# A two-layer decoder trunk with 32 experts: one weight transfer per expert, no cast copies in the first layer, and another order on ScalarE

## The diff under test

The host lays an expert's w1, w3 and w2 beside each other in one float32 row per partition, and an expert's load or gather is one transfer of 3 MB in place of three of 1 MB. The first layer casts no expert to memory: all its 32 experts are loaded as casts. The second layer's 8 stay. The key, value and query weights are cast straight to their buffers by GpSimd's queue at the end of the first expert stage, at the places where SyncE fetched them. ScalarE copies a tile's logits after the second half of the next tile's z, not before it.

```diff
-CVT = ([5 + (27 * i + 13) // 9 for i in range(9)], [5 + (27 * i + 13) // 8 for i in range(8)])
+CVT = ([], [5 + (27 * i + 13) // 8 for i in range(8)])
...
-    w13_d = din("w13", [2, NEXP * 256, 4096])
-    w2_d = din("w2", [2, NEXP * 128, 4096])
+    wex_d = din("wexp", [2 * NEXP * 128, 12288])
...
                 if i > 0:
                     turn_out(i - 1)
-                    logits_out(i - 1)
                 if l == 0 and i + 1 < len(tiles):
                     norm_out(i + 1, (1,))
+                if i > 0:
+                    logits_out(i - 1)
...
-            for c in range(3):
-                dst = WEX[l][s][:, c * 4096:(c + 1) * 4096]
-                if SOURCE[l][i] == 'cast':
-                    pool.dma_start(out=dst, in_=third(l, e, c)).then_inc(d_wp[s], 16)
-                else:
-                    src, nr = (w13_f, 2 * NEXP * 256) if c < 2 else (w2_f, 2 * NEXP * 128)
-                    pool.indirect_dma_start(out=dst, out_offset=None, in_=src, in_offset=bass.IndirectOffsetOnAxis(ap=R[l]["widx"][:, c, e:e + 1], axis=0),
-                                            bounds_check=limits[nr - 1], oob_is_err=False).then_inc(d_wp[s], 16)
+            if SOURCE[l][i] == 'cast':
+                pool.dma_start(out=WEX[l][s][:, :], in_=expert(l, e)).then_inc(d_wp[s], 16)
+            else:
+                pool.indirect_dma_start(out=WEX[l][s][:, :], out_offset=None, in_=wex_d[:, :], in_offset=bass.IndirectOffsetOnAxis(ap=R[l]["widx"][:, e:e + 1], axis=0),
+                                        bounds_check=limits[2 * NEXP * 128 - 1], oob_is_err=False).then_inc(d_wp[s], 16)
+
+        def load_qkv(i):
+            last = NE[0] - NSLOT
+            if i == last:
+                pool.dma_start(out=wkv[:].rearrange("p k m -> p (k m)"), in_=wkv_d[:, :]).then_inc(d_wkv, 16)
+            for q in {last + 1: (2,), last + 2: (3,), last + 4: (0, 1)}.get(i, ()):
+                pool.dma_start(out=wqr[q][:].rearrange("p k m -> p (k m)"), in_=wq_d[:, 8192 * q:8192 * (q + 1)]).then_inc(r_wq.sem(q), 16)
...
                 load_expert(l, i + NSLOT)
+                if l == 0 and i >= NE[0] - NSLOT:
+                    pool.wait_ge(p_y.sem, p_y.at[0, i, 3])
+                    load_qkv(i)
...
         for i in range(NT[0]):
+            pool.wait_ge(p_proj.sem, p_proj.at[0, i, 0])
             if todo:
                 keep(0, *todo.pop(0))
-            keep_q(i)
         prefetch(0)
```

More of the change, by code:

```diff
@@ L40 @@
 AHEAD = 5
-CVT = ([5 + (27 * i + 13) // 9 for i in range(9)], [5 + (27 * i + 13) // 8 for i in range(8)])
+CVT = ([], [5 + (27 * i + 13) // 8 for i in range(8)])
 NY = 4
-CONV_CASTS = 18
 XTILES = [(0, 128), (128, 176)] + [(176 + 128 * k, 304 + 128 * k) for k in range(8)]
@@ L123, in build @@
     wout_d = din("wout", [128, NJ * D])
-    w13_d = din("w13", [2, NEXP * 256, 4096])
-    w2_d = din("w2", [2, NEXP * 128, 4096])
-    w13_f = w13_d.rearrange("l r m -> (l r) m")
-    w2_f = w2_d.rearrange("l r m -> (l r) m")
+    wex_d = din("wexp", [2 * NEXP * 128, 12288])
     wr_d = din("wr", [2, 128, NJ * 36])
@@ L139, in build @@
     ysc = [dtmp(f"ysc{i}", [2 * ROWS[i], D]) for i in range(2)]
-    wbf = [dtmp(f"wbf{i}", [len(CVT[i]) * 128, 12288], BF16) for i in range(2)]
-    wbq = dtmp("wbq", [128, NJ * 2560], BF16)
+    wbf = [dtmp(f"wbf{i}", [max(1, len(CVT[i])) * 128, 12288], BF16) for i in range(2)]
     bdr = dtmp("bdr", [3, NBIAS], BF16)
@@ L259, in build @@
         for name, shape, dt in (
-                ("gate", [128, nti], F32), ("itok", [128, nti], U32), ("idst", [128, nti], U32), ("widx", [128, 3, nov], U32),
+                ("gate", [128, nti], F32), ("itok", [128, nti], U32), ("idst", [128, nti], U32), ("widx", [128, nov], U32),
                 ("fd", [128, nti], F32), ("ft", [128, nti], F32), ("END", None, None), ("gk", [128, 2, nt], F32), ("gmax", [128, nt], F32), ("gd", [128, nt, 4], F32), ("gexp", [128, nt, 4], F32),
@@ L359, in by_phase, with expert @@
         return rows.rearrange("(t f) d -> f t d", f=4)
[L361 to L364, removed]
+    def expert(l, e):
+        return wex_d[(l * NEXP + e) * 128:(l * NEXP + e + 1) * 128, :]
     sem = nc.alloc_semaphore
@@ L392, in build @@
             s = i % NSLOT
-            h, n = (d_ws[s], 16) if SOURCE[l][i] == 'kept' else (d_wp[s], 48)
+            h, n = (d_ws[s], 16) if SOURCE[l][i] == 'kept' else (d_wp[s], 16)
             got[h] = got.get(h, 0) + n
             weights_in[l, i] = (h, got[h])
[L398 to L403, removed]
+    cast_no = {k: n for n, k in enumerate((l, k, c) for l in range(2) for k in range(len(CVT[l])) for c in range(3))}
     JG = [(j, g) for j in range(NJ) for g in range(4)]
@@ L1319, in route @@
             dve.wait_ge(vc.sem, vc.up())
-            for h in range(2):
-                dve.tensor_scalar(out=r["widx"][:, h, :], in0=wrow[:], scalar1=2.0, scalar2=float(h), op0=ALU.mult, op1=ALU.add)
-            dve.tensor_copy(out=r["widx"][:, 2, :], in_=wrow[:]).then_inc(v_rt.sem, 1)
+            dve.tensor_copy(out=r["widx"][:], in_=wrow[:]).then_inc(v_rt.sem, 1)
             dve.wait_ge(p_rt.sem, p_rt.at[l, 'tab'])
@@ L1506, in gpsimd_program @@
         for n in sorted({ROWS[l] - 1 for l in range(2)} | {2 * ROWS[l] - 1 for l in range(2)} |
-                        {2 * NEXP * 256 - 1, 2 * NEXP * 128 - 1}):
+                        {2 * NEXP * 128 - 1}):
             reg = pool.alloc_register(f"bnd{n}")
@@ L1517, in load_x, with keep @@
             pool.dma_start(out=xs[i % 3][0:b - a, :], in_=by_phase(xe_d[a:b, :])).then_inc(r_xs.sem(i), 16)
[L1519 to L1529, removed]
+        def keep(l, k, c, deep=2):
+            n = cast_no[l, k, c]
+            if n >= deep:
+                pool.wait_ge(*r_cv.of(n - deep))
+            pool.dma_start(out=wbf[l][k * 128:(k + 1) * 128, c * 4096:(c + 1) * 4096], in_=expert(l, CVT[l][k])[:, c * 4096:(c + 1) * 4096]).then_inc(r_cv.sem(n), 16)
         def load_expert(l, i):
@@ L1612, in gpsimd_program @@
                 load_w(j + 1)
[L1613 to L1616, removed]
+            if j >= 2 and j % 3 and todo:
+                keep(0, *todo.pop(0), deep=1)
             if j == 2:
@@ L1707, in kept @@
             for c in range(3):
-                sp.wait_ge(*r_cv.of(cast_no['e', l, k, c]))
+                sp.wait_ge(*r_cv.of(cast_no[l, k, c]))
             sp.dma_start(out=WEX[l][s][:, :], in_=wbf[l][k * 128:(k + 1) * 128, :]).then_inc(d_ws[s], 16)
@@ L1722, in load_h @@
             sp.dma_start(out=cqh[i % 2][0:n, :], in_=hres[0][a:a + n, :]).then_inc(r_ch.sem(i), 16)
[L1724 to L1727, removed]
         last = NE[0] - NSLOT
[L1730 to L1737, removed]
         for i in (7, 8, 9):
             sp.wait_ge(*r_hr.of(hr_no[0, i]))
+        sp.wait_ge(p_y.sem, p_y.at[0, last + 2, 3])
         load_h(0)
@@ L1743, in sync_program @@
         sp.wait_ge(p_y.sem, p_y.at[0, last + 4, 3])
-        load_wq(0)
-        load_wq(1)
         for i in range(NY):
@@ L1864, in prepare @@
     w3 = f('expert_w3').reshape(2, NEXP, NJ, 128, 256)
-    w13 = np.concatenate([w1, w3], 4)
-    shared['w13'] = np.ascontiguousarray(w13.transpose(0, 1, 3, 2, 4)).reshape(2, NEXP * 256, 4096)
-    del w13, w1, w3
     w2 = f('expert_w2').reshape(2, NEXP, 2, 128, D)
-    shared['w2'] = np.ascontiguousarray(w2.transpose(0, 1, 3, 2, 4)).reshape(2, NEXP * 128, 4096)
+    wexp = np.empty((2, NEXP, 128, 12288), np.float32)
+    v = wexp[..., 0:8192].reshape(2, NEXP, 128, NJ, 512)
+    v[..., 0:256] = w1.transpose(0, 1, 3, 2, 4)
+    v[..., 256:512] = w3.transpose(0, 1, 3, 2, 4)
+    wexp[..., 0:8192] = v.reshape(2, NEXP, 128, 8192)
+    wexp[..., 8192:12288] = w2.transpose(0, 1, 3, 2, 4).reshape(2, NEXP, 128, 4096)
+    shared['wexp'] = wexp.reshape(2 * NEXP * 128, 12288)
+    del w1, w2, w3, v
     wr = np.concatenate([f('router_group_w'), f('router_expert_w')], -1)
```

## The program it belongs to

```python
for layer in range(2):
    if layer == 0:
        # h @ w_in (2048 x 4096), GLU, causal depthwise conv of width 31, LayerNorm, silu, @ w_out
        mix = conformer_conv(h, ...)
    else:
        q = rope_partial(h @ w_q + b_q, pos)             # 2048 x 2048
        mix = swa_with_sinks(q, k_sh, v_sh, sinks) @ w_o + b_o
    h = layer_norm(ALPHA * h + mix, ...)
    ffn = hier_moe(h, ...)      # top-1 of 4 groups, top-2 of its 8 experts
    h = layer_norm(ALPHA * h + ffn, ...)
    if layer == 0:
        k_sh = rope_partial(h @ w_k + b_k, pos); v_sh = h @ w_v + b_v
# one expert, D = 2048, F = 256:
#   (silu(x @ w1) * (x @ w3) * gate) @ w2
```

## The kernel as it stood

| what | value |
|---|---|
| time, median of 3 runs | 2768.5 us (2765.62 to 2821.06) |
| profiled execution | 2782.53 us; span 2781.4 us, granted clock 0.817 |
| busy: TensorE, VectorE, ScalarE, GpSimd | 1803.1, 1094.8, 913.6, 439.3 us |
| first expert matmul of layer 1 of 2; the last slot's scatter ends its chain piece from | 796.0 us; 1413.6 us |
| token gather that the first expert slot waited for, from | 782.9 us |
| moved by the transfer engines | 503.20 MB, mean 181 GB/s |
| chain that ended last: wait for expert weights | 20% of the span |

### Profiler output for the unedited kernel

The page is one execution under the profiler, slowest core; times in us unless marked ns, Lnnn a source line. Parts: engine busy times, 40 slices in busy tenths (PEclk is TensorE's granted clock), DMA queues, the critical chain, the costliest instruction groups (busy, mean ns, idle before and its releaser), DMA issues.

```text
span 2781.4 us, 40653 instructions; the slowest of 8 cores (2729.6 to 2781.4 us)
## 1 busy us (share of the span) xinstructions
PE 1803.1 (65%) x15825; PEld 1229.1 (44%) x15825; DVE 1094.8 (39%) x1580; ACT 913.6 (33%) x1288; POOL 439.3 (16%) x541
## 2 busy tenths in 40 slices
PE   1999996888653366656626897779944656466510
PEld 1777673344343355545512333335543545354410
DVE  0666552655441122222235563545451122122259
ACT  1588776445211122222212334532211222122200
POOL 1000000000031233332200000000022232333200
PEclk8999997999776688888967997569967788788865
DMA  8399999996599999999964758779579999999967
GB/s 118 52 137 138 139 137 148 152 158 176 119 193 196 208 219 209 214 210 212 245 241 171 214 151 130 126 131 201 180 145 189 225 202 210 205 208 201 211 244 269
DMA packets 103564, 503.20 MB, mean 181 GB/s; under 512 B 44025, under 2 KB 44153, under 8 KB 52450
## 3 DMA queue, kind: packets, MB, share of 16 engines
q0 software_dynamic: 79984, 311.42, 65.4%
q1 hardware_dynamic: 23394, 189.18, 20.1%
HBM read 906.09 MB, written 209.43 MB: 401 GB/s over the span
## 4 chain that ended last, share of the span: by engine, by line
PE 43%; DMA 29%; another core or an unknown queue 8%; DVE 7%; issue 6%; ACT 6%; POOL 1%; DVEq 0%; ACTq 0%; SPq 0%; POOLq 0%
DMA wex<-w 20%; PE ps L625 10%; PE ps L683 7%; PE ps L724 6%; PE ps L545 4%; PE ps L547 4%; DMA wsl<-win 3%; PE ps L694 3%; DMA xg<-hrow,g_itok 2%; DMA xs<-xe 2%; PE ps L594 2%; PE ps L526 2%; ACT z L892 1%; PE ps L585 1%
## 5 line engine op out<-in xcount | busy, mean ns | idle before, releaser
L683 PE MATMUL ps<-xT,wex 128*128 128x128 bf16 x6208 | 426.7, 238 | 402.9 <-DMA wex<-w 363.9
L683 PEld LDWEIGHTS ps<-xT,wex 128*128 128x128 bf16 x6208 | 416.2, 108 | 438.8 <-issue 426.4
L1351 DVE TENSOR_TENSOR hid<-ps,sa 128x256 bf16<-128x256 f32 x97 | 41.2, 425 | 836.4 <-ACT sa L958 799.1
L958 ACT ACTIVATE sa<-ps 128x256 f32<-128x256 f32 x97 | 37.2, 383 | 814.1 <-PE ps L683 716.3
L694 PE MATMUL ps<-wex,hid 128*128 128x512 bf16 x776 | 193.6, 394 | 95.3 <-DVE hid L1351 80.8
L855 ACT ACTIVATE z<-ps,cf_sb 32x300 bf16<-32x300 f32 x256 | 236.0, 922 | 32.9 <-PE ps L526 30.4
L1593 POOL DMA_INDIRECT ysc<-y,g_idst x97 | 99.0, 1021 | 793.8 <-DVE y L1359 763.7
L1098 DVE SCALAR_TENSOR_TENSOR Y<-ps,cf_sb,fs 32x300 bf16<-32x300 f32 x256 | 134.8, 527 | 132.1 <-ACT fs L869 128.9
L1359 DVE TENSOR_SCALAR y<-ps,g_gate 128x512 f32<-128x512 f32 x194 | 144.2, 749 | 73.8 <-PE ps L694 64.4
L625 PE MATMUL ps<-wout,z 128*128 128x512 bf16 (+1 forms) x640 | 163.4, 414 | 0.0
L965 ACT ACTIVATE y<-ps,g_gate 128x512 f32<-128x512 f32 x194 | 131.3, 687 | 63.1 <-PE ps L694 59.4
(11 more groups left out here) (213 smaller groups left out, 2535.4 us busy)
## 6 DMA issues: line engine op xcount, KB each, us to landing
wex<-w POOLq DMA_DIRECT2D x141, 1024.0 KB
wbf<-w POOLq DMA_DIRECT2D x51, 1024.0 KB, 22.2
wex<-wbf SPq DMA_DIRECT2D x17, 3072.0 KB, 21.4
hres<-rt SPq DMA_DIRECT2D x17, 1024.0 KB, 14.0
wsl<-win POOLq DMA_DIRECT2D x16, 1024.0 KB, 19.0
rt<-xe SPq DMA_DIRECT2D x9, 1024.0 KB, 21.4
cq_h<-hres SPq DMA_DIRECT2D x9, 1024.0 KB, 9.0
cq_ya<-ysc SPq DMA_DIRECT2D x9, 1024.0 KB, 7.2
```

Source lines behind the costliest of these rows:

```text
L683: m = pe.matmul(PH_[:, c:c + 128], lhsT=w13[:, kc, c:c + 128], rhs=xt[:, kc, :], start=(kc == 0), stop=(kc == NJ - 1))
```

## Measured

Slower: a run takes 2.8% more time than it did.

| what | before | after |
|---|---|---|
| time, median | 2774.24 us (4 runs) | 2849.32 us (4 runs) |
| ratio after to before | | 1.0279, interval 1.0241 to 1.0317 |
| profiled execution, span | 2781.4 us | 2846.8 us |

The change made the kernel 2.8% slower. The experiments ran on two other chips: the first four on one where the kernel before took 2803.26 us, the last four on one where it took 2777.93 us. Where stages of different chips are compared, the text says so. In some executions one die, or both, had a lower granted clock and took some per cent longer; the ratios and the times of the experiments leave these out, and the stages of the first experiment are read on core 0, whose die was not held back.

The account below looks back on a forecast made before the run. The prediction took the transfer engines to bound the first expert stage, about 631 us of the span, where the change costs time. Its terms, +82 - 45 - 33 - 20 + 8 = -8 us, gave 2760 us, range 2695 to 2835.

Parts of the forecast that it names:

- The price of the lost copies: First expert stage: nine experts lose their cast copy at 9.1 us each, +82 us in a stage that is full.
- the longer transfer: Both expert stages: 3 MB transfers cast a few per cent cheaper on some 56 cast experts of 18 us, -45 us.
- the query weights: End of the first expert stage: they come as casts at half the rate, mostly beside the first tiles' sums, +8 us.
- ScalarE's order: First layer's projection: z's second half ahead of the logits removes a 3.7 us TensorE wait nine times, -33 us.
- The convolution: Convolution: casts to memory keep the transfer engines full and slow TensorE; with part of them gone, -20 us.
- The prediction's other case: Expert stages: a longer transfer casts no faster, so 45 us come back and the time is about 2805 us.

Follow-up runs that it names:

- the first four: Changed kernel with experts' copies back, 2801.67 us; query weights' copies back, 2848.53; three 1 MB transfers, 2859.55; kernel before with ScalarE's new order, 2791.25 and 2784.42.
- the last four: Changed kernel with nine expert loads left out, 2686.52 us; with ScalarE's old order, 2892.13; with both kinds of copies back, 2788.93; unaltered, 2851.33.
- the first experiment: The changed kernel with the nine cast copies of the first layer's experts put back: 2801.67 us, one run.

## Afterwards

### Why the prediction was wrong

The prediction was 2760 us, about no change; the measured time was 2849.32 us against 2774.24, slower by 2.8%, and outside the range of 2695 to 2835 us.

The main cause is the loss of cast copies ahead of a stage whose transfer engines are full. Nine experts and 10.5 MB of query weights had been cast to memory in stages bound by TensorE and fetched as bf16; now they are cast in, or right behind, the first expert stage. With both kinds of copies put back, and all else as changed, the kernel took 2788.93 us in place of 2851.33, and the stretch from the fifth expert slot to the first key matmul 607 us in place of 734.

Term by term, on the slowest core of the two profiles:

| stretch | forecast | measured | from the profiles |
|---|---|---|---|
| start to first projection matmul | -20 | -10 | 469.6 to 459.2 |
| first projection | -33 | -42 | 255.6 to 213.9 |
| its end to the fifth expert slot | 0 | +4 | 121.5 to 125.3 |
| fifth to last expert slot | +82, less a part of 45 | +88 | 556.6 to 644.2 |
| last slot to first key matmul | +8 | +32 | 51.7 to 84.1 |
| keys, queries, attention, second projection | 0 | +5 | 622.3 to 627.7 |
| second expert stage | the rest of -45 | -14 | 583.8 to 569.9 |
| last sums and norm | 0 | +2 | 120.3 to 122.5 |
| sum | -8 | +65 | 2781.4 to 2846.8 |

Between the -8 us of the forecast and the +65 us of the profiles lie 73 us. The two expert stages hold half of them: together they were to cost 37 us more and cost 74 us more. The stretch behind the last slot holds 24.

- The price of the lost copies was right in mechanism and near in size. It was taken from the two queues' rates, 18.4 us for a cast of 3.15 MB and 9.3 us for a plain fetch. With the nine loads left out altogether the first expert stage, from the fifth slot to the last, fell by 166 us, 18.5 us a cast. With the experts' copies back it was 560.2 us in place of 648.7, 9.8 us an expert; with the query weights' copies back as well 551.5, 10.8 us an expert. So a fetch costs 7.7 to 8.7 us there, and the forecast difference of 9.1 us was about 1 us short.
- The step that failed most is that the longer transfer would save 45 us on 56 cast experts. It was drawn from 159 GB/s in one stretch with 2 MB casts against 137 in another with 1 MB casts, which differ in where they write and in what else runs. Measured with three 1 MB transfers in the otherwise changed kernel: one transfer saves 5 us in the first expert stage, no more than the chips of the two profiles differ by, and 7 to 17 in the second, by the profile that it is set against. It costs 8 us from the last projection matmul to the first expert matmul (79.4 against 71.8) and about 5 us ahead of the second expert stage, as small stores land later beside it: 45.9 us after issue in place of 21.8. The spans were 9 us apart, not 45.
- The second step that failed is that the query weights would come mostly beside the first sums for +8 us. The sums wait for the last scatter and for the norm's gains, and these landed beside the casts 29 us and 25 us after issue, where it was 14 and 9. The stretch behind the last slot was 84.1 us where it was to be 60. With the query weights' copies alone put back it was 51.0 us, as before; with three 1 MB transfers an expert it stayed at 83.6 us, so it is these casts and not the experts' longer transfers. The copies took 34 us off this stretch when the experts are casts (84.9 to 51.0) and 31 us when the experts' copies are back (85.9 to 55.3). The slots ahead of it took 20 us longer in the first case and 9 us less in the second, both across chips that differ by some 5 us; why the fetches cost time there in the first case is open.
- ScalarE's order was read rightly, as a wait of 3.7 us in each of nine tiles, and was worth more: with the old order in the changed kernel the time was 2892.13 us in place of 2851.33, and the projection 256 us in place of 214. Of these 42 us 28 are waits of TensorE. The other 14, which the prediction did not have, are its matmuls' busy time, 216.4 us with the old order and 202.4 with the new, where the granted clock was 0.92 and 0.97. What the prediction did not see is that this gain needs room on the transfer engines. In the kernel before, the new order alone took the projection only to 247 us, and with all copies back it was 253 us on the slowest core, for there the row stores' landing (24.4 us median against 4.8) ends last. With the experts' copies alone back, one cast a tile, it was 213.8 us. Without the order, the freed engines gave nothing (256 us).
- The convolution gave 10 us and not 20; with the experts' casts put back into it its end moved by 14 us.
- The 5 us between the first key matmul and the second expert stage were not in the sum. They are of the kind of the 8 us above: the changed kernel's chain waits there 23 us for a 1 MB store beside 3 MB casts, and with three 1 MB transfers the stretch took 621.9 us, as before (622.3).

The prediction's other case, that longer transfers cast no faster, came about in part. It forecast +37 us where the profiles have +65, and 24 of these 28 us are the query weights'; the other misses nearly cancel.

### What to carry to other kernels

Price a move of transfers by the stage into which it moves them: a cast that costs nothing beside matmuls costs its full time on all engines where the next wait is for weights, here 18.5 us for 3 MB against 7.7 to 10 us for a fetch of the copy. A small store or a scatter that a stage's start waits for should not be issued beside large loads, above all not beside loads with long packets. When a wait on one engine is taken away, ask what ends second: here the new order was worth 42 us of the projection where the transfer engines' share was 0.25, and 9 us where it was 0.86.

### What the runs showed of the hardware that was not expected

A small store is held up by the length of the packets beside it. In the changed kernel's profile three 3 MB casts were issued on GpSimd's queue at 674.1 and 682.8 us, and a 1 MB and a 0.5 MB store on SyncE's queue at 682.3 and 684.4; the 0.5 MB store landed 45.9 us after issue, at 730.3, while the median landing of such stores was 3.7 us. In those 45.9 us the casts' queue finished 305 packets of 22 KB and 2.2 us on average, and SyncE's 288 packets of 0.2 us. In the same place of the kernel with three 1 MB transfers an expert, the casts' packets were of 7.5 KB and 0.8 us, and the store landed after 21.8 us. As an estimate from these figures, with one of the casts' packets ahead of each of the stores': 288 packets are 18 for each of 16 engines, and 18 times 2.4 us is 43 us, 18 times 1.0 us is 18 us, near both landings. That the two queues take turns packet by packet is read from these counts and not tried by itself. The store did not have to wait until the casts had ended: between 730.3 and 740 us, behind its landing, the casts' queue moved another 1.18 MB.

A plain fetch ran at about twice a cast's rate for the same bf16 bytes: the 28.3 MB of casts in the nine loads left out took 179 us of the software queue's time (158 GB/s), and the 38.8 MB of fetches that came with all copies back took 123 us of the hardware queue's (20.1% of 2781.9 us less 15.3% of 2849.9 us, 315 GB/s). A cast reads twice the bytes, 56.6 MB less being read from memory with those nine loads left out (867.30 to 810.67 MB), so the rates are alike when counted on the float32 side.
